# A two-branch mixer and FFN layer on eight cores: stores, weight places and late work in another order, and the attention bias as a factor after the exponential

## The edit

In the key and value stage the order of the steps is new, the first four key products run in two halves of the contraction as the halves of their weights land, the inputs x of chunks 4 and on are loaded later, the value buffer has three places in place of two, and the stores of keys and values stand in another order among the loads of x. The cached keys go through a ring place and are loaded, with the cached values, behind the weight units 7 and 8.

In the attention each head's values lie beside 64 columns of ones, so that one matmul with 128 columns gives values and denominator. The sample's bias is no longer added by a matmul: ScalarE turns the whole table of a block into exponentials at the block's third step, and VectorE multiplies the exponentials of the scores by it (`AS.mul`). The finished sums are copied out of PSUM before their reciprocal is taken.

The units of the ring have other places and another order among the bias loads; the output weights are loaded once, ahead of the bias tables (2, 1) and (3, 0), and serve prompt and sample. `_late_plan` interleaves the prompt's output projection with the sample's merge projections, and the two gate rows of the FFN are computed after the sixth FFN tile, in place of ahead of the first.

```diff
...
-    out += [("N", 4), ("N", 5), ("K", 0), ("N", 6), ("N", 7), ("K", 1), ("KR", 0), ("N", 8), ("K", 2), ("KR", 1), ("N", 9), ("K", 3), ("K3", 0),
-            ("KR", 2), ("V", 0), ("T", (1, 0)), ("K3", 1), ("KR", 3), ("N", 10), ("V", 1), ("T", (1, 1)), ("K3", 2), ("N", 11), ("T", (1, 2)), ("V", 2),
-            ("K3", 3), ("T", (1, 3)), ("N", 12), ("V", 3)]
-    for i, c in enumerate((4, 5, 6, 7)):
-        t = ((0,), (1, 2), (3,), ())[i]
-        out += [("K", c)] + ([("K3", c - 1)] if i else []) + [("T", (2, q)) for q in t] + [("V", c), ("KR", c)] + ([("N", 13 + i)] if i < 1 else [])
+    out += [("K", 0), ("K", 1), ("KR", 0), ("K", 2), ("KR", 1), ("K", 3), ("KR", 2), ("V", 0), ("N", 4), ("KR", 3), ("K3", 0), ("V", 1), ("N", 5),
+            ("K3", 1), ("N", 6), ("V", 2), ("K3", 2), ("N", 7), ("V", 3), ("K3", 3)] + [("T", (1, i)) for i in range(4)]
+    out += [("K", 4), ("N", 8), ("KR", 4), ("V", 4), ("K", 5), ("N", 9), ("KR", 5), ("V", 5), ("K3", 4), ("K", 6), ("N", 10), ("KR", 6), ("V", 6),
+            ("K3", 5), ("T", (2, 0)), ("K", 7), ("N", 11), ("T", (2, 1)), ("KR", 7), ("V", 7), ("T", (2, 2)), ("K3", 6), ("T", (2, 3)), ("N", 12)]
     for g in (2, 3, 4):
         nxt = [("T", (g + 1, i)) for i in range(4)] if g < 4 else [None] * 4
         s = 3 * (g - 2)
         more = [("N", 14), ("N", 15), ("N", 16)] if g == 2 else [None] * 3
-        out += [("KS", (g, 0)), ("K3", 7) if g == 2 else None, ("KS", (g, 1)), more[0], ("R1", (g, 0)), nxt[0], ("VS", s), nxt[1], more[1],
+        out += [("KS", (g, 0)), ("N", 13) if g == 2 else None, ("KS", (g, 1)), ("K3", 7) if g == 2 else None, more[0], ("R1", (g, 0)), nxt[0], ("VS", s), nxt[1], more[1],
                 ("KS", (g, 2)), ("R1", (g, 1)), nxt[2], ("VS", s + 1), nxt[3], more[2],
                 ("KS", (g, 3)), ("R1", (g, 2)), ("VS", s + 2), ("R1", (g, 3))]
...
@@ -141,14 +139,14 @@
...
-        if oc in (1, 2):
-            dense.append(("ROW", oc - 1))
+        if oc in (2, 3):
+            dense.append(("ROW", oc - 2))
         for t in range(2):
...
-        if i >= 2:
-            out.append(("AV", steps[i - 2]))
-    return out + [("AV", steps[-2]), ("AV", steps[-1])] + dense
+
+        while av <= i - (2 if steps[av][2] else 3):
+            out.append(("AV", steps[av]))
+            av += 1
+    return out + [("AV", k) for k in steps[av:]] + dense
+
+
+def _late_plan():
+
+
+    S = lambda oc, names: [("S" + n, oc) for n in names]
+    out = S(0, "BD") + [("WO", 0), ("WO", 1), ("NQ", 0), ("WO", 2), ("NQ", 1), ("WO", 3), ("NQ", 2), ("WO", 4), ("NQ", 3), ("WO", 5), ("T2", (0, 0)), ("T2", (0, 1)), ("NQ", 4)]
+    out += S(0, "AC") + [("T2", (0, 2)), ("NQ", 5)] + S(1, "BD") + [("U", "g10")] + S(1, "AC") + [("T2", (0, 3))] + S(2, "BDAC") + S(3, "BD") + [("U", "g11")] + S(3, "AC")
+    out += [("U", "pn1"), ("WO", 6)] + S(4, "BD") + [("NQ", 6), ("WO", 7)] + S(4, "AC") + [("NQ", 7)] + S(5, "BD") + [("U", "up0")] + S(5, "AC") + S(6, "BDAC") + S(7, "BDAC")
+    out += [("T2", (1, i)) for i in range(4)] + [("U", "up1"), ("WO", 12), ("U", "up2"), ("WO", 8), ("NQ", 12), ("WO", 9), ("NQ", 8), ("WO", 10), ("NQ", 9), ("WO", 11), ("NQ", 10), ("NQ", 11)]
+    return out
...
     kf = sb("kf", [128, 3, 8, 2, 64], F32, Z + 33280)
     W = Z + 53792
...
     blkF = sb("blkF", [128, 128], F32, W)
     xin, xh = sb("xin", [128, 4, D], F32, W + 20480), sb("xh", [128, 8, D], BF16, W + 36864)
-    vf = sb("vf", [128, 2, 8, 2, 64], F32, W + 53248)
-    sqf, kb = sb("sqf", [128, 3, 512], F32, W + 61440), sb("kb", [128, 2, 512], BF16, W + 16384)
+    vf01, vf2 = sb("vf01", [128, 2, 8, 2, 64], F32, W + 53248), sb("vf2", [128, 8, 2, 64], F32, Z + 47616)
...
     T1, T2 = sb("T1", [128, 1088], F32, W + 58720), sb("T2", [128, 1088], F32, W + 63072)
+    raw = sb("raw", [128, 2, 257], F32, W + 57472)
     EB = sb("EB", [128, 2, 2, EBW], BF16, W)
...
-        in_unit("k", 4, 1024, ("KS.mm", (4, 3)))
+
+        ring.take("ring4", ("k",), (("KS.mm", (4, 3)),))
+        for half in range(2):
+            f = slice(4 * half, 4 * half + 4)
+            e.dma_start(out=R[4][:, f, :], in_=win[:, f, 1024:1536]).then_inc(*dma("k%d" % half))
...
-                elif c == 6:
-
-                    for h in range(8):
-                        e.dma_start(out=ckb[:, h, :, :], in_=ck[h].rearrange("(p c) d -> p c d", c=4)).then_inc(*dma("ck"))
-                    for h in range(8):
-                        e.dma_start(out=V_c[:, h, :, :], in_=cv[h].rearrange("(p c) d -> p c d", c=4)).then_inc(*dma("cv"))
-                    e.dma_start(out=poolw[:, :, :], in_=pool_w.rearrange("g c d -> c g d")).then_inc(*dma("tables2"))
-                    e.dma_start(out=pmask[:, :], in_=pmask_d).then_inc(*dma("tables2"))
...
         e.wait_ge(*at("K.tr", 7))
-        e.wait_ge(*at("nv0", 2))
-        e.wait_ge(*at("nv1", 3))
+        for q in range(1, 4):
+            e.wait_ge(*at("nv%d" % (q % 3), q))
         p16 = pT_p[:, :, :, :].rearrange("p g s c -> p (g s) c")
         e.memset(p16[:, :, 0:8], 0.0).then_inc(*inc("P.pad0"))
         e.memset(p16[:, :, 264:272], 0.0).then_inc(*inc("P.pad"))
+        mod_unit(7, 0)
+        mod_unit(8, 3)
+
+        head = lambda h: (lambda r: r[:, h // 2, (h % 2) * 256:(h % 2 + 1) * 256])
+        unit(("ck",), 4, [(head(h), ck[h].rearrange("(p c) d -> p (c d)", c=4)) for h in range(8)], ("ck.tr", 3))
+        e.dma_start(out=poolw[:, :, :], in_=pool_w.rearrange("g c d -> c g d")).then_inc(*dma("tables2"))
+        e.dma_start(out=pmask[:, :], in_=pmask_d).then_inc(*dma("tables2"))
+        e.wait_ge(*at("init.ones"))
+        for h in range(8):
+            e.dma_start(out=V_c[:, h // 2, :, (h % 2) * 128:(h % 2) * 128 + 64], in_=cv[h].rearrange("(p c) d -> p c d", c=4)).then_inc(*dma("cv"))
 
         def eb_load(j, t):
             n = 2 * j + t
             if n >= 2:
-                e.wait_ge(*at("AS.mm", (j - 1, t, 8)))
+                e.wait_ge(*at("AS.mul", (j - 1, t, 8)))
             else:
-                e.wait_ge(*at("PV.mm", (3, 3)))
+                e.wait_ge(*(at("S.mm", (3, 3)) if t == 0 else at("PV.mm", (3, 3))))
             w = sum(_step_width(t, k) for k in range(4, 9))
             e.dma_start(out=EB[:, t, :, 0:w], in_=eb_d[j, t, :, :, 0:w]).then_inc(*dma("EB%d" % t, (j, t)))
 
-        mod_unit(7, 4)
-        mod_unit(8, 0)
         mod_unit(9, 3)
-        pn_unit("p", 0, 4)
-        g_unit("p", 0, 0, 0)
-        g_unit("p", 0, 1, 1)
-        row_unit(0, 0, 3)
+        pn_unit("p", 0, 0)
+        g_unit("p", 0, 0, 1)
+        g_unit("p", 0, 1, 3)
         eb_load(0, 0)
+        row_unit(0, 0, 4)
         eb_load(0, 1)
         row_unit(0, 1, 2)
         eb_load(1, 0)
-        pn_unit("p", 1, 3)
-        g_unit("p", 1, 0, 2)
+        pn_unit("p", 1, 1)
+        g_unit("p", 1, 0, 4)
         eb_load(1, 1)
+        g_unit("p", 1, 1, 2)
         eb_load(2, 0)
-        g_unit("p", 1, 1, 0)
+        o_unit(0, 3)
+        o_unit(1, 0)
         eb_load(2, 1)
         eb_load(3, 0)
-        o_unit("p", 0, 1)
-        o_unit("p", 1, 4)
+        g_unit("s", 0, 0, 4)
         eb_load(3, 1)
-        pn_unit("s", 0, 3)
-        g_unit("s", 0, 0, 2)
-        g_unit("s", 0, 1, 0)
+        pn_unit("s", 0, 1)
+        g_unit("s", 0, 1, 2)
 
         def xadd(key, xr, tmp):
             e.wait_ge(*at("O1.ga", key))
             e.tensor_tensor(out=xr, in0=xr, in1=tmp, op=ALU.add).then_inc(*inc("O1.x", key))
...
-        up_unit(1)
-        up_unit(2)
+        n = 0
+        for step, k in late_plan:
+            if step == "U":
+                if k == "g10":
+                    g_unit("s", 1, 0, 4)
+                elif k == "g11":
+                    g_unit("s", 1, 1, 2)
+                elif k == "pn1":
+                    pn_unit("s", 1, 1)
+                else:
+                    up_unit(int(k[2]))
+            elif step == "WO":
+                e.wait_ge(*(at("xhalo") if k == 12 else at("x%d" % k, ("res", k))))
+                for j in range(2):
+                    cols = slice(j * 512, (j + 1) * 512)
+                    if k == 12:
+                        xadd((k, j), xhalo[:, cols], otmp[0:2, n % 3, :])
+                    else:
+                        xadd((k, j), xres_p[:, k, cols] if k < 8 else xres_s[:, k - 8, cols], otmp[:, n % 3, :])
+                    n += 1
+        row_unit(1, 0, 3)
+        row_unit(1, 1, 0)
         dn_units = [(j, u) for j in range(2) for u in range(3)]
 
...
+                up_unit(3)
+                up_unit(4)
             if hi_ % 2:
...
+        def key_mm(c, half):
+            if half == 0:
+                take("main1", ("K", c), ("K.n", c))
+            for kc in range(4 * half, 4 * half + 4):
+                i = e.matmul(ps[:, bank[("K", c)], :], lhsT=htok(c)[:, kc, :], rhs=R[4][:, kc, :], start=kc == 0, stop=kc == 7)
+            if half:
+                i.then_inc(*inc("K.mm", c))
...
+                elif c == 0:
+                    for half in range(2):
+                        e.wait_ge(*at("k%d" % half))
```

(202 more changed lines are left out.)

141 lines of the change are left out of this document (51 added, 90 removed).

## The computation

```python
def _layer(x, cond, attend, ...):
    sa, ca, ga, sf, cf, gf = _modulation(cond, w_mod, b_mod)
    h = _modulated_norm(x, norm_mix_g, sa, ca)
    p, q, k, v, gp, gn = _mixer_inputs(h, w_in, q_norm_g, k_norm_g)   # k, v of the prompt are outputs too
    na = attend(q, k, v)
    pool = _pool_mixer(p, pool_w, pool_scale)
    x = x + ga * _merge(pool, na, gp, gn, w_pool_proj, w_na_proj, w_o)
    h = _modulated_norm(x, norm_ffn_g, sf, cf)
    x = x + gf * _conv_ffn(h, w_up, ffn_conv_w, ffn_conv_b, w_down)
    return x, k, v

# the sample's attention: 8 x 16 window with a relative bias, and 512 cached context keys
    s_loc = jnp.einsum("bhrnqd,bhrnkd->bhrnqk", qb, kb).astype(jnp.float32) * scale + bias
    s_loc = jnp.where(mask, s_loc, NEG_INF)
    s_ctx = jnp.einsum("bhrnqd,bhkd->bhrnqk", qb, k_ctx).astype(jnp.float32) * scale
    prob = jax.nn.softmax(jnp.concatenate([s_loc, s_ctx], axis=-1), axis=-1).astype(v.dtype)
    o = einsum(prob[..., :nk], vb) + einsum(prob[..., nk:], v_ctx)

# D_MODEL 1024, 8 heads of 64, D_POOL 512, D_FF 2816; prompt 32 x 256 tokens, sample 2 x 2048
```

## Baseline

| what | before |
|---|---|
| median of 3 runs | 909.67 us (908.68 to 910.73) |
| the profiled execution's own time | 904.64 us |
| its span on the slowest core | 903.1 us |
| PE busy | 764.6 us (85%) |
| DVE busy | 446.3 us (49%) |
| ACT busy | 367.9 us (41%) |
| POOL busy | 249.0 us (28%) |
| PE busy in 100 to 120 us of the span, DMA share there | 4.99 us, 1.14 |
| PE busy in 320 to 340 us, DMA share there | 12.66 us, 1.03 |
| PE busy in 540 to 560 us, granted clock there | 13.23 us, 0.77 |
| exponential of scores, 128x514, ACT, mean of one | 603 ns |
| exponential of scores, 128x776, ACT, mean of one | 817 ns |
| load of one weight unit from w_mod, 1,024 KB, issue to landing | 15.1 us |
| load of one weight unit from w_up, two halves of 512 KB | 8.1 us |
| load of one bias table, 708 KB, issue to landing | 6.4 us |

### One profiled run, no edit

The page is one execution under the profiler, slowest core; times in us unless marked ns, Lnnn a source line. Parts: engine busy times, 40 slices in busy tenths (PEclk is TensorE's granted clock), DMA queues, the critical chain, the costliest instruction groups (busy, mean ns, idle before and its releaser), DMA issues.

```text
span 903.1 us, 14582 instructions; the slowest of 8 cores (893.3 to 903.1 us)
## 1 busy us (share of the span) xinstructions
PE 764.6 (85%) x4908; PEld 405.8 (45%) x4908; DVE 446.3 (49%) x674; ACT 367.9 (41%) x642; POOL 249.0 (28%) x245
## 2 busy tenths in 40 slices
PE   0068369897778869888999977999999999999997
PEld 0034135454423323333458734655566655544443
DVE  1047235349554313223464465888888888711121
ACT  4066135587353323333263143565656565500000
POOL 2016240011100110100571280444444343422232
PEclk9999789999778889999999997999999999999999
DMA  9998980646584092811999999244333322343111
GB/s 185 205 184 152 213 138 1 94 75 85 81 152 79 6 144 36 126 30 22 289 125 153 155 122 161 26 61 58 48 48 48 48 47 36 48 94 76 53 70 70
DMA packets 91946, 86.76 MB, mean 96 GB/s; under 512 B 3298, under 2 KB 83042, under 8 KB 91876
## 3 DMA queue, kind: packets, MB, share of 16 engines
q0 software_dynamic: 75056, 57.74, 46.7%
q1 hardware_dynamic: 16820, 28.10, 10.9%
HBM read 133.09 MB, written 10.49 MB: 159 GB/s over the span
## 4 chain that ended last, share of the span: by engine, by line
PE 67%; DMA 10%; ACT 6%; issue 6%; POOL 5%; DVE 5%; ACTq 0%; POOLq 0%; DVEq 0%; SPq 0%
PE ps L774 17%; PE ps L791 12%; PE ps L778 9%; PE ps L679 5%; DMA sb_ring<-w_in 5%; PE ps L691 3%; DMA nv<-sb_vf 3%; PE ps L730 3%; DMA sb_EB<-eb 2%; PE ps L656 2%; PE ps L635 2%; PE ps L541 2%; PE ps L552 2%; PE ps L563 2%; PE ps L639 2%
## 5 line engine op out<-in xcount | busy, mean ns | idle before, releaser
L985 DVE SCALAR_TENSOR_TENSOR sb_tab<-ps,sb_cvec,sb_tab 128x510 f32<-128x510 f32 (+1 forms) x264 | 197.7, 749 | 39.1 <-ACT sb_tab L969 20.0
L774 PE MATMUL ps<-sb_hT_p,sb_ring 128*128 128x512 bf16 x704 | 156.9, 382 | 5.5 <-DVE sb_GF L977 5.5
L969 ACT ACTIVATE sb_tab<-ps,sb_cvec 128x512 f32<-128x512 f32 x132 | 102.6, 777 | 105.9 <-PE ps L774 68.6
L441 POOL TENSOR_TENSOR sb_actT<-sb_tab 128x512 bf16<-128x512 f32 x66 | 83.9, 1272 | 147.9 <-ACT sb_tab L953 147.9
L791 PE MATMUL ps<-sb_ring,sb_actT 128*128 128x512 bf16 x528 | 114.1, 379 | 0.0
L774 PEld LDWEIGHTS ps<-sb_hT_p,sb_ring 128*128 128x128 bf16 x704 | 69.1, 98 | 85.5 <-issue 7.9
L985 DVE SCALAR_TENSOR_TENSOR sb_th<-sb_th,ps 128x512 f32<-128x512 f32 (+1 forms) x48 | 33.0, 688 | 123.6 <-PE ps L691 101.1
L778 PE MATMUL ps<-sb_hT_s,sb_ring 128*128 128x258 bf16 x704 | 83.9, 279 | 1.5 <-DVE sb_hT_s L982 1.5
L791 PEld LDWEIGHTS ps<-sb_ring,sb_actT 128*128 128x128 bf16 x528 | 51.7, 98 | 62.1
L778 PEld LDWEIGHTS ps<-sb_hT_s,sb_ring 128*128 128x128 bf16 x704 | 69.8, 99 | 16.5 <-issue 1.7
L891 ACT ACTIVATE sb_PT<-ps 128x514 bf16<-128x514 f32 (+1 forms) x72 | 44.2, 614 | 71.4 <-PE ps L639 71.1
(11 more groups left out here) (167 smaller groups left out, 1079.1 us busy)
## 6 DMA issues: line engine op xcount, KB each, us to landing
sb_ring<-w_mod POOLq DMA_DIRECT2D x12, 1024.0 KB, 15.1
sb_ring<-w_up POOLq DMA_DIRECT2D x22, 512.0 KB, 8.1
sb_ring<-w_in POOLq DMA_DIRECT2D x16, 512.0 KB, 16.2
sb_xin<-xs SPq DMA_DIRECT2D x9, 512.0 KB, 7.6
sb_xin<-xp SPq DMA_DIRECT2D x8, 512.0 KB, 11.1
sb_ring<-w_in POOLq DMA_DIRECT2D x4, 1024.0 KB, 33.3
sb_ring<-w_o POOLq DMA_DIRECT2D x4, 1024.0 KB, 15.5
sb_xres_p<-xp SPq DMA_DIRECT2D x8, 512.0 KB, 8.0
```

Of the source, the lines that this page charges most:

```text
L441: e.tensor_tensor(out=dst, in0=tab[:, s, 0, :], in1=tab[:, s, 1, :], op=ALU.mult).then_inc(*inc("act.T", k))
L774: i = e.matmul(ps[:, b, :], lhsT=r[:, kc, o0:o0 + 128], rhs=hT_p[:, kc, t * 512:(t + 1) * 512], start=kc == 0, stop=kc == 7)
L969: e.activation(out=dst, in_=src, func=AF.Identity, scale=cvc[:, ch, 1:2], bias=cvc[:, ch, 3:4]).then_inc(*inc("cv.%s0" % nm, k))
L985: return e.scalar_tensor_tensor(out=out, in0=a, scalar=s, in1=b, op0=op0, op1=op1)
```

## Timing with the edit

Run time went up by 0.68%.

The changed kernel takes 913.29 us (median of 11 runs) against 909.67 us. The ratio of the undisturbed runs is 1.0068, with a 95% interval of 1.0038 to 1.0098: it is slower by 0.7%, about 6 us. Two of the 11 runs of the kernel before fell into a slower state of the chip and are left out of the ratio. The profiled execution took 915.09 us, with a span of 913.5 us on the slowest core (before: 904.64 and 903.1 us), so the two profiles lie 10.4 us apart, some 4 us more than the ratio says.

A forecast was written before the change was run, and what follows sets the result against it. TensorE was taken to bound the FFN from about 556 us, with gains only before it: key and value stage 15 us, sample's attention 10 net, late stage 10. Together 35 us: 875 us, 855 to 898 in 8 cases of 10.

The forecast's parts named there:

- the other side: Whole kernel: output weights ahead of tables and ScalarE exponentials stall TensorE 6 us per block, early stage DMA-bound; 918 us, slower 0.07.
- the late bias tables: Sample's attention: tables (0, 0) and (2, 1) queue behind more weight units and are wanted two steps earlier; 8 us lost.
- the exponentials of the tables: Sample's attention: each block's table costs ScalarE about 2.5 us in one piece, eight times, about half felt; 10 us lost.
- the table that the chain waited for before: Sample's attention: the bias load the chain waits for, 19.70 us, starts sooner; 5 us won.
- Its other condition: Early stage: stays bound by DMA, part of the case of about 918 us; slower 0.07.
- The identity matmuls: Sample's attention: leaving out 40 identity pairs of 0.33 us each wins 13 us at most, likelier 9.
- Freeing the PSUM banks of the sums before the reciprocal: Sample's attention: PSUM freed before the 1.78 us reciprocals gives perhaps 5 of 8 blocks 1 us each.
- Values and ones in one matmul: Sample's attention: four matmuls of 0.34 us a step become a pair of 0.22 us; 72 steps win 9 us.
- The key and value stage: Third value buffer and later cached-key loads remove a 25.64 us store wait; part returns as input waits; 15 us won.
- The late stage: After the sample's attention: interleaving, one load of the output weights and the moved gate rows give 10 us.

## Looking back

### Why the prediction was wrong

The forecast was 875 us, faster; the measured time is 913.29 us, slower by 0.7%. It lies 15 us above the range of 855 to 898 us, 5 us under the time that was named for the other side. Two terms of the sum failed: the late bias tables, counted at 8 us lost, and the exponentials of the tables, counted at half their length, 10 us. Together they cost 44 us, because a wait or a long instruction in ScalarE's queue holds back TensorE in full. The main cause is the exponential that ScalarE takes of each block's whole bias table: it stands at the block's third step in an in-order queue, ahead of the exponentials that free TensorE's PSUM banks, and it waits there for tables that land late. With those eight instructions left out of the changed kernel (so that the raw bias is multiplied in), and nothing else altered, the ratio to the kernel before fell from 1.0068 to 0.9640, 39 us. The kernel without them is 33 us faster than the one before.

What the 39 us consist of: with the loads of the bias tables placed ahead of the weight units, the changed kernel ran at 0.9821, 22.5 us less; leaving the exponentials out of that kernel gave 21.8 us more (0.9581), 44.3 us in all. So the late tables cost 22.5 us as long as ScalarE waits for them, and the exponentials, 19.6 us of busy time, cost about their full length even when the tables are there. Without the exponentials the late tables cost only 5.4 us, and the intervals of the two times overlap; that is the difference between 44 and 39. TensorE's waits for ScalarE in the sample's attention follow: 9.3 us before, 50.1 in the changed kernel, 26.5 with the tables first, 12.6 with the exponentials out as well. About 5 us of each of the two gains came back through TensorE's clock (granted 0.84, then 0.91, then 0.94 in this stage), which the prediction did not count for this stage. Moving the exponential from the third to the fifth step of the block, where the table is first used, gave back 14.4 us with nothing else altered (0.9910).

Point by point:

- The prediction gave the exponentials 2.5 us each and counted half, 10 us in eight blocks. The length was right (2.46 us mean). The half, for which no reason was given, was not: they cost 21.8 us with the tables in time. TensorE had little slack behind them, since the query-key matmuls have one pair of PSUM banks, which the step's exponential frees. ScalarE's low share of busy time before (41%) does not help; the room is not at the moment that matters. The Trainium skill, ScalarE: Activation LUTs, Rules for kernel authors, budgets "~0.3µs per ACTIVATE" and about 0.83 ns per element for one whose bias is a pointer operand, an estimate of 2.65 us for 2,832 elements; this one passes no bias, and the trace has 2.56 us.
- It gave the place of the tables in GpSimd's queue 8 us lost, for tables (0, 0) and (2, 1), and 5 us won, for the table that the chain waited for before, (1, 1). The 5 us held: TensorE's 5.5 us for that table are gone. The 8 us are the step that failed most. The mechanism was named, more weight units ahead of two tables and a demand two steps earlier, but as a small term of its own, added to the exponentials. ScalarE stood 16.3 us for the two tables that were named, and 9.2 us for two more, (2, 0) and (3, 1), that were not. Through ScalarE's queue, a late table stops the exponentials of all steps behind it, and with them TensorE. The single worst wait (11.59 us of ScalarE, 12.86 us of TensorE, behind the two output weight units) was already more than the 8 us for all. What came was in the main the case named for the other side, at 918 us, with 0.07 for being slower. It asked for stalls of TensorE of 6 us a block; TensorE stood 50.1 us behind ScalarE, 41 us more than before, 5.1 us a block. Its other condition, an early stage still bound by DMA, came in part.
- The identity matmuls: 9 us forecast for leaving them out. With the tables first, the kernel without any table exponential ran at 0.9581 with multiplications and at 0.9689 with identity matmuls: 9.8 us, give or take 5. That term held, in a kernel that pays no exponential for it. With the exponentials in, the trade is a loss: 0.9821 against 0.9689, 12 us.
- Freeing the PSUM banks of the sums before the reciprocal: 5 us forecast. TensorE's 7.9 us of waits for them are gone. That term held too, as far as the waits show; no run isolates it.
- Values and ones in one matmul: 9 us forecast, from 0.34 us a step down to 0.22. In the changed kernel the step takes 0.31 us where a query-key matmul follows (361.09 to 361.40 us). In the kernel with identity matmuls and tables first it is 0.23 us where a matmul with 128 rows follows (353.65 to 353.88 us). The two head matmuls of 64 columns had been running partly beside each other (0.14 us from the start of one pair to the next, 385.00 to 385.14 us of the kernel before, where a pair with 128 columns takes 0.23), so little was there to win: 0.03 times 72 steps, an estimate of 2 us, while query-key matmuls follow. No run puts the ones back alone. The Trainium skill, TensorEngine Tiling (Array Packing), section When to Use Tiling, has a stationary operand of 64 columns as the case for twofold column tiling; by that rule the old form could run packed, and the 0.14 us agree.
- The key and value stage: 15 us forecast, 9.8 measured, and the next stage took 6.6 back. The third value buffer did not take the store's wait away. The prediction had the fifth value chunk waiting for its buffer; in the trace of the kernel before it was the seventh, which wanted the place of the second store (landed at 106.98 us). With three places the seventh wants that of the first store, which was issued at 71.83 us and took 30.42 us, to 102.25 us. So VectorE waited 11.1 us for a store of values after the change and 10.6 us before, at the same chunk. Of the gain, 5.4 us are there at the first key matmul (48.65 in place of 54.10 us), which starts on the first half of its weights. In the query stage, the layout with ones splits each logarithm and each normalisation into two halves of 64 partitions, and a half takes as long as the whole did: 30 times 378 ns in place of 15 times 379 on ScalarE, 30 times 443 ns in place of 15 times 443 on VectorE. That these 12 us of extra work (5.6 on ScalarE, 6.7 on VectorE), and the loads of weights and cached keys moved there, make the 6.6 us is argued and was not isolated.
- The late stage: 10 us forecast, 2.5 measured. From the last query-key matmul to the first FFN matmul 5.5 us are won, and 3.0 us are given back between the first and last up-projection, where the two gate rows now stand (a piece of 3.57 us at 582.46 us of the chain). The sample's output chunks still come every 6.7 us (543.98 to 550.67 us) behind GpSimd's additions, as before (6.9 us).

### What to carry to other kernels

An instruction that waits for a load belongs in an in-order queue at the place of its first use, not ahead of it, and on an engine with nothing urgent behind it; its share of busy time does not tell whether there is room. When work moves off the bottleneck engine onto one that feeds it, and the same change delays that work's input, do not count the two costs as small terms of their own: price the whole wait at the instruction that stands behind. In a queue of loads, order by when each is wanted; here the tables ahead of the weight units gave 22.5 us.

### What was not expected of the hardware

- A ScalarE or VectorE instruction on 64 partitions took as long as one on 128: 378 against 379 ns (logarithm, 256 elements from PSUM), 443 against 443 ns (multiplication, 256 elements). Splitting these by partitions doubled their time.
- Two matmuls of 257 columns with a 128x128 weight took 0.23 us from the start of the pair to a following matmul with 128 rows, but 0.31 us to one with 64 rows, at the full clock. The timeline of the kernel with identity matmuls and tables first, at a granted clock of 1.00:

```profile
353.65 0.38 PE L680 MATMUL ps<-sb_PT,sb_V_c 128*128 128x257 bf16 x2
353.88 0.38 PE L661 MATMUL ps<-sb_EB,sb_identB 128*128 128x257 bf16 x2
354.19 0.28 PE L665 MATMUL ps<-sb_Q_s,sb_KT_s 64*128 64x257 bf16 x2
354.41 1.04 PE L715 MATMUL ps<-sb_pooled_p,sb_ring 128*128 128x512 bf16 x4
...
359.56 0.38 PE L680 MATMUL ps<-sb_PT,sb_V_s 128*128 128x257 bf16 x2
359.87 0.28 PE L665 MATMUL ps<-sb_Q_s,sb_KT_s 64*128 64x257 bf16 x2
```

The value pair at 353.65 us is followed after 0.23 us by the identity pair (128 rows), that one after 0.31 us by the query-key pair (64 rows), and the value pair at 359.56 us after 0.31 us by a query-key pair. So a switch from 128 to 64 rows cost about 0.08 us here, and the 0.33 us of an identity pair before a query-key matmul (343.56 to 343.89 us of the kernel before) held that switch, which stays when the pair goes. The reading rests on the timeline; no run isolates it.
